# Output projection of the short convolution: one pair of tiles plain, seven pairs by seven products of half blocks

### What does this kernel compute?

```python
def short_conv_mixer(h, conv_buf, w_in, w_conv, w_out):
    b_g, c_g, v, z = jnp.split(h @ w_in, 4, axis=-1)
    ...
    y = b_g * conv * jax.nn.silu(z)
    return y @ w_out, padded[:, -(CONV_WIDTH - 1):]
...
xp = xp + gate_p * rms_norm(op, g_post[l])
```

### What was edited?

The first pair of output tiles is computed plainly in four parts of half blocks, the first two of which need only the upper half of `y`. The other seven pairs use seven products of 24 matmuls each. Their mixed blocks of `y` are made on VectorE and ScalarE at the start, over the space of `X` and `tiles`. VectorE takes over the weights' low parts from GpSimd. The scaled results go to memory, and `X` and `tiles` are loaded around the end of the last pair. The last tile of `y` is written straight to `tiles`.

```diff
+        TH2, TL2 = at("t_hi_out", xo, [P, 4, HK, HALF], F32R), at("t_lo_out", bo, [P, KT, 2, HALF], F32R)
+        BH, BL = (at(f"b12_{n}", xo + i * HK * HALF, [P, HK, HALF], F32R) for i, n in enumerate(("hi", "lo")))
...
-            load_w(Chunk(W_COUT))
-            load_w(Chunk(W_COUT + 1))
-            park_y(m)
-            sp.wait_ge(y_parked, 32 * KT)
-            sp.dma_start(B1[:, 12 * T:], y_park[:, 12 * T:]).then_inc(x_landed[3], 16)
-            sp.wait_ge(w_used, W_COUT)
-            sp.dma_start(X[:, :], x_in).then_inc(x1_back, 16)
-            sp.wait_ge(w_lo_ready, W_COUT)
+            sp.wait_ge(w_lo_ready, operand(m, 0, 5).at(1))
+            load_part(UNITS, 2, WR[:, 1, :], raw_landed[1])
+            load_part(UNITS + 1, 2, RA21[:, :], a21_landed)
+            load_part(UNITS + 1, 3, RS1[:, :], a21_landed)
+            sp.wait_ge(w_lo_ready, operand(m, 0, 6).at(1))
+            load_part(UNITS + 1, 3, RA22[:, :], a22_landed)
+            sp.wait_ge(w_used, operand(m, 0, 6).at(1))
+            sp.dma_start(B1[:, 12 * T:15 * T], y_park[:, 12 * T:15 * T]).then_inc(x_landed[3], 16)
+            for i, (unit, part) in enumerate(((UNITS, 1), (UNITS, 3), (UNITS + 1, 0), (UNITS + 1, 1))):
+                sp.wait_ge(w_lo_ready, W_PLAIN + i + 1)
+                load_part(unit, part, WR[:, i % 2, :], raw_landed[i % 2])
...
+            def park_pair(q):
+                v = pair_unit(q)[1]
+                for j in range(2):
+                    sp.wait_ge(co["scaled"][j], q + 1)
+                    for a, src in enumerate(((C11, C12), (C21, C22))[j]):
+                        c = (2 * q + j) * T + a * HALF
+                        sp.dma_start(y_park[:, c:c + HALF], src[v][:, :]).then_inc(y_parked, 16)
+            def x_back(g):
+                c = slice(4 * g * T, 4 * (g + 1) * T)
+                sp.dma_start(X[:, c], x_in[:, c]).then_inc(x_landed[g], 16)
...
+            for g, idx in enumerate((1, 2)):
+                sp.wait_ge(w_used, pair_operand(PAIRS - 1, idx).at(1))
+                x_back(g)
+            load_w(Chunk(W_KV))
+            load_w(Chunk(W_KV + 1))
+            park_pair(PAIRS - 2)
+            sp.wait_ge(w_used, pair_operand(PAIRS - 1, 4).at(1))
+            sp.wait_ge(y_parked, 32 * (KT - 1) + 64 * (PAIRS - 1))
+            b1_back(0, 4)
+            b1_back(4, 8)
+            x_back(2)
+            sp.wait_ge(w_used, pair_operand(PAIRS - 1, 6).at(1))
+            b1_back(8, 12)
+            x_back(3)
+            b1_back(12, 14)
+            park_pair(PAIRS - 1)
+            sp.wait_ge(y_parked, 32 * (KT - 1) + 64 * PAIRS)
+            b1_back(14, 16)
...
+            def plain_part(c, banks, blocks, first, ready):
+                pe.wait_ge(w_hi_ready, c.at(1))
+                for (hi, lo), bank, halves_ready in zip(blocks, banks, ready):
+                    for k in range(HK):
+                        if k % (HK // 2) == 0:
+                            pe.wait_ge(y_ready, halves_ready[k // (HK // 2)])
+                        for x in (hi, lo):
+                            pe.matmul(PS[:, bank, 0:HALF], WH[:, c.slot, k * P:(k + 1) * P], x(k),
+                                      start=(first and k == 0 and x is hi), stop=False, skip_group_check=True)
+                pe.wait_ge(w_lo_ready, c.at(1))
+                for (hi, lo), bank in zip(blocks, banks):
+                    for k in range(HK):
+                        last = pe.matmul(PS[:, bank, 0:HALF], WL[:, c.slot, k * P:(k + 1) * P], hi(k),
+                                         start=False, stop=(not first and k == HK - 1), skip_group_check=True)
+                last.then_inc(w_used, 1)
+            pe.wait_ge(u_done, KT)
+            pe.wait_ge(part_evac, evacuated(UNITS - 2, "c21"))
+            B12 = [lambda k: BH[:, k, :], lambda k: BL[:, k, :]]
+            plain_part(Chunk(W_PLAIN), (0, 1), (B11, B12), True, ((1, 2), (3, 4)))
+            plain_part(Chunk(W_PLAIN + 1), (2, 7), (B11, B12), True, ((1, 2), (3, 4)))
+            plain_part(Chunk(W_PLAIN + 2), (0, 1), (B21, B22), False, ((5, 7), (6, 8)))
+            plain_part(Chunk(W_PLAIN + 3), (2, 7), (B21, B22), False, ((5, 7), (6, 8)))
...
+            U_1, U_2, U_3, U_4 = mixed_out(0, 0, 0), mixed_out(1, 1, 1), mixed_out(2, 0, 1), mixed_out(3, 1, 0)
+            def pair_products(q):
+                n, u, before = pair_unit(q)
+                a, b, c = (0, 1, 2) if u else (3, 4, 5)
+                if q == 1:
+                    pe.wait_ge(z_ready, KT)
+                elif q == 2:
+                    for j in range(2):
+                        pe.wait_ge(co["evac"][j], 1 + BEGUN)
+                else:
+                    pe.wait_ge(co["evac"][0], q - 1 + BEGUN)
+                product(pair_operand(q, 0), *B11, a, True, False)
+                pe.wait_ge(part_evac, evacuated(before, "c12"))
+                if q == 1:
+                    pe.wait_ge(t_lo, 7)
+                product(pair_operand(q, 1), *U_1, c, True, False)
+                pe.wait_ge(part_evac, evacuated(before, "c21"))
+                if q == 1:
+                    pe.wait_ge(t_lo, 8)
+                product(pair_operand(q, 2), *U_2, b, True, False)
+                pe.wait_ge(part_copied, copied_to(n, "p1"))
+                product(pair_operand(q, 3), *B21, a, False, True)
+                pe.wait_ge(part_evac, evacuated(n, "u2"))
+                if q == 1:
+                    pe.wait_ge(t_lo, 9)
+                product(pair_operand(q, 4), *U_3, b, False, False)
+                pe.wait_ge(part_copied, copied_to(n, "p5"))
+                product(pair_operand(q, 5), *B22, c, False, True)
+                pe.wait_ge(part_evac, evacuated(n, "u3"))
+                if q == 1:
+                    pe.wait_ge(t_lo, 10)
+                product(pair_operand(q, 6), *U_4, b, False, True)
...
+            for q in range(1, PAIRS):
+                pair_products(q)
+            column_rstd(co["sq_used"], PAIRS, 1)
...
+            y_high(0, 1, 0)
+            y_high(0, 1, 1)
             silu(KT - 1)
-            round_w(Chunk(W_COUT))
-            round_tiles(None, y_hi, W_COUT - 1)
-            def project_out(w0, s, ahead):
+            round_plain(0)
+            y_high(1, 0, 0)
+            y_high(1, 1, 0)
+            round_plain(1)
+            y_high(1, 0, 1)
+            y_high(1, 1, 1)
+            round_plain(2)
+            round_plain(3)
+            def mixed_out(kind, kh, a, raw):
+                act.wait_ge(t_raw, raw)
+                act.activation(TH2[:, kind, :, :], part_block(B1, kh, a), ACT.Copy).then_inc(t_hi, 1)
+            mixed_out(0, 0, 0, 8)
...
-            project_out(y_hi, y_ready, co, 0)
+            part_lo(Chunk(W_PLAIN + 1), WR[:, 1, :])
+            for h in range(2):
+                for a in range(2):
+                    y_low(1, a, h)
+            part_lo(Chunk(W_PLAIN + 2), WR[:, 0, :])
+            modulation(KT - 1)
+            dve.wait_ge(mod_done, ADA0 + KT)
+            scale_table(2 * KT, ("gpost", 0), 0.0)
+            step(dve.memset(ACC[:, :], 0.0))
+            dve.sem_inc(gain_ready, 1)
+            dve.wait_ge(y_ready, 8)
+            def mix_out(out, x, y):
+                dve.tensor_tensor(part_block(B1, *out), part_block(B1, *x), part_block(B1, *y), ALU.subtract).then_inc(t_raw, 1)
+                raws[0] += 1
+                dve.wait_ge(t_raw, raws[0])
...
+            mix_out((0, 0), (0, 1), (0, 0))
+            mix_out((0, 1), (1, 1), (0, 1))
+            part_lo(Chunk(W_PLAIN + 3), WR[:, 1, :])
+            mix_out((1, 1), (1, 1), (0, 0))
+            mixed_out(0, 0, 0, 6, 10)
+            part_sum(RS1[:, :], RA21[:, :], RS1[:, :], ALU.add, (a21_landed, UNITS * 32 + (A21_TURNS + 32)))
+            mix_out((1, 0), (1, 0), (1, 1))
+            part_lo(pair_operand(1, 0), RA11)
...
+            def pair_sums(q):
+                n, v, _ = pair_unit(q)
+                b, c = (1, 2) if v else (4, 5)
+                part_lo(pair_operand(q, 1), RS1[:, :])
+                if q == 1:
+                    mixed_out(1, 1, 1, 7, 11)
+                part_sum(RA21[:, :], RA11, RA21[:, :], ALU.subtract, (raw_landed[0], PART_TURNS + 16 * (n + 3)), (part_sums, summed(n, 1)))
+                part_sum(RA11, RS1[:, :], RA11, ALU.subtract, (part_sums, summed(n, 3)), (w_lo_ready, pair_operand(q, 1).at(1)))
+                part_lo(pair_operand(q, 2), RA11)
+                pair_add(q - 1, 0)
+                pair_samples(q - 1, 0)
+                part_lo(pair_operand(q, 3), RA12)
+                part_sum(RA12, RA12, RA11, ALU.subtract, (part_sums, summed(n, 2)), (w_lo_ready, pair_operand(q, 3).at(1)))
+                if q == 1:
+                    mixed_out(2, 0, 1, 8, 11)
+                dve.wait_ge(w_used, pair_operand(q, 2).at(1))
+                dve.wait_ge(part_copied, copied_to(n, "p1"))
+                if q == 1:
+                    dve.wait_ge(z_ready, KT)
+                else:
```

(168 more changed lines are left out.)

95 lines of the change are left out of this document (70 added, 25 removed).

### Where does the old version spend its time?

The page is one execution under the profiler, slowest core; times in us unless marked ns, Lnnn a source line. Parts: engine busy times, 40 slices in busy tenths (PEclk is TensorE's granted clock), DMA queues, the critical chain, the costliest instruction groups (busy, mean ns, idle before and its releaser), DMA issues.

```text
span 2233.1 us, 42941 instructions
## 1 busy us (share of the span) xinstructions
PE 2098.3 (94%) x16472; PEld 1932.5 (87%) x16472; DVE 1084.6 (49%) x1703; ACT 712.4 (32%) x1045; POOL 363.9 (16%) x163
## 2 busy tenths in 40 slices
PE   6789999999999999899987999996999989989995
PEld 4679999999999999899977999996888855569995
DVE  2687777777777777422277510025444332232224
ACT  3233333333333333322254333332444421122221
POOL 0100000000000000333322333332122200003332
PEclk9899999999999999999998999998999999999997
DMA  9945556655656566622213122225221357742224
GB/s 359 394 157 204 197 194 200 203 200 179 211 194 203 184 208 232 229 80 85 85 57 142 66 76 85 77 83 184 76 86 58 112 186 221 236 140 85 84 76 103
DMA packets 109609, 347.78 MB, mean 156 GB/s; under 512 B 12082, under 2 KB 16306, under 8 KB 108146
## 3 DMA queue, kind: packets, MB, share of 16 engines
q1 hardware_dynamic: 108402, 344.66, 45.5%
q0 software_dynamic: 1152, 2.36, 0.6%
HBM read 327.15 MB, written 19.82 MB: 155 GB/s over the span
## 4 chain that ended last, share of the span: by engine, by line
PE 59%; issue 24%; POOL 5%; DMA 5%; SPq 3%; DVE 3%; ACT 1%; POOLq 0%; DVEq 0%; ACTq 0%
PE ps L654 21%; PE ps L658 10%; PE ps L589 6%; POOL w_lo L551 5%; PE ps L627 3%; PE ps L596 3%; PE ps L850 2%; PE ps L865 2%; DMA s<-adastream 2%; PE ps L881 2%; PE ps L1010 2%; PE ps L979 2%; PE ps L938 1%; SPq L484 1%; SPq L487 1%
## 5 line engine op out<-in xcount | busy, mean ns | idle before, releaser
L551 POOL TENSOR_TENSOR w_lo<-w_raw,w_hi 128x1024 fp32r<-128x1024 f32 (+1 forms) x151 | 356.6, 2362 | 1838.2 <-ACT w_hi L1059 1838.2
L589 PE MATMUL ps<-operand_hi,w_hi 128*128 128x288 f32 (+1 forms) x1728 | 472.5, 301 | 26.5 <-DVE operand_lo L1415 22.4
L589 PE MATMUL ps<-operand_lo,w_hi 128*128 128x288 f32 (+1 forms) x1728 | 470.5, 298 | 0.0
L589 PEld LDWEIGHTS ps<-operand_hi,w_hi 128*128 128x128 f32 (+1 forms) x1728 | 328.0, 190 | 29.9 <-issue 20.0
L1059 ACT ACTIVATE w_hi<-w_raw 128x1024 fp32r<-128x1024 f32 (+1 forms) x151 | 156.4, 1036 | 548.0 <-PE ps L596 431.4
L589 PEld LDWEIGHTS ps<-operand_lo,w_hi 128*128 128x128 f32 (+1 forms) x1728 | 327.9, 190 | 0.1
L654 PE MATMUL ps<-t_hi,w_hi 128*128 128x288 f32 x992 | 274.4, 302 | 5.3 <-DVE c_v L1563 2.8
L654 PE MATMUL ps<-t_lo,w_hi 128*128 128x288 f32 x992 | 267.9, 296 | 0.0
L596 PE MATMUL ps<-operand_hi,w_lo 128*128 128x288 f32 (+1 forms) x1728 | 246.9, 295 | 0.0
L596 PEld LDWEIGHTS ps<-operand_hi,w_lo 128*128 128x128 f32 (+1 forms) x1728 | 235.1, 187 | 0.0
L1633 DVE TENSOR_TENSOR acc<-acc,tmp 128x576 f32<-128x576 f32 x32 | 76.5, 2389 | 303.5 <-ACT tmp L1179 303.5
(11 more groups left out here) (268 smaller groups left out, 3061.4 us busy)
## 6 DMA issues: line engine op xcount, KB each, us to landing
w_raw<-wstream SPq DMA_DIRECT2D x205, 512.0 KB, 3.4
ada_ring<-adastream SPq DMA_DIRECT2D x146, 512.0 KB, 4.2
a<-wstream SPq DMA_DIRECT2D x62, 512.0 KB, 5.0
ada_first_ring<-adastream SPq DMA_DIRECT2D x36, 512.0 KB, 9.7
s<-wstream SPq DMA_DIRECT2D x31, 512.0 KB, 5.7
page_t<-pages SPq DMA_DIRECT2D x48, 320.0 KB, 3.3
page_latent<-pages SPq DMA_DIRECT2D x56, 256.0 KB, 3.0
page_t_end<-pages SPq DMA_DIRECT2D x16, 320.0 KB, 3.5
```

What stands on the lines that cost most here:

```text
L551: pool.tensor_tensor(WL[:, n.slot, 0:width], WR[:, n.slot, 0:width], WH[:, n.slot, 0:width].bitcast(F32), ALU.subtract).then_inc(w_lo_read ...
L589: pe.matmul(PS[0:cols, 2 * p + a, 0:HALF], WH[:, c.slot, kk * cols:(kk + 1) * cols], x[:, k * T + a * HALF:k * T + (a + 1) * HALF], start= ...
```

### What were the times without the change?

| what | value |
|---|---|
| median of the runs | 2234.84 us |
| the profiled execution | 2234.94 us, span 2233.1 us |
| granted TensorE clock, mean | 0.972 of full speed |
| TensorE busy | 2098.3 us (94%), 16472 matmuls |
| VectorE busy | 1084.6 us (49%) |
| ScalarE busy | 712.4 us (32%) |
| GpSimd busy | 363.9 us (16%) |
| VectorE makes a low part of 128x1024 weights, mean of one | 1225 ns |
| GpSimd does the same, mean of one | 2362 ns |
| VectorE 128x576 add, scale, of the residual, mean of one | about 750 ns |

### What was expected?

TensorE was taken to bound the projection: -22.3 (fewer matmuls) - 15 (start) + 9 (first pair's wait) - 1 (end) = -29 us, so 2206 us. The range was 2196 to 2217 us, with 8 chances in 10.

### Did it help?

New time over old: 0.9893, so faster.

| | before | after |
|---|---|---|
| median of the runs | 2233.08 us (4 runs, 2230.14 to 2236.24) | 2210.14 us (4 runs, 2206.10 to 2210.78) |
| profiled execution, span | 2233.1 us | 2209.0 us |
| matmuls | 16472 | 16304 |
| VectorE / ScalarE / GpSimd busy | 1084.6 / 712.4 / 363.9 us | 1175.6 / 752.9 / 288.4 us |

Of the four runs before, three gave the 2234.84 us named at the start. The ratio to the kernel before is 0.9893, with a 95% interval of 0.9874 to 0.9913: 23 us faster. The changed kernel was measured a second time, on another chip: 0.9905 (0.9886 to 0.9923).

What follows compares the result with a forecast made beforehand.

Steps and rivals of the forecast that it cites:

- 168 matmuls fewer: Output projection: 192 + 7 x 7 x 24 = 1368 matmuls instead of 1536, at 132.6 ns each, worth 22.3 us.
- Cheaper start: Projection start: TensorE's 7.5 and 10.2 us of standing, 17.7 in all, shrink to 3 us, a gain of about 15.
- The first seven-product pair waits 9 us: VectorE's mixed blocks and low parts, about 24 us, outlast what the plain parts hide; TensorE waits about 9 us.
- TensorE full from the second pair on: Later pairs of the projection: VectorE has roughly 18 us of work per 22.3 us pair, so TensorE never waits.
- The rival in which VectorE and ScalarE hold each pair to 27 us: Seven pairs, chained by buffers, take 27 us each instead of 22.3 (+33 us), about 2239 us; no separate chance given.
- The end of the projection: Last accumulating add shrinks from 2.40 us beside GpSimd to 0.75 us, about 1 us gained.
- "The reloads ... should stay ahead of" the residual: Behind the projection: reloads, issued in the order the residual takes its tiles, stay ahead of it; no cost counted.

### Why the prediction held, and which of its terms were off

The kernel became 1.07% faster (ratio 0.9893, interval 0.9874 to 0.9913), 2233.1 to 2210.1 us. The main cause is that the output projection issues 168 matmuls fewer (1368 for 1536), and from the second seven-product pair on at a pace within about 1% of the old one, 134.2 ns a matmul for 132.6. With an eighth product of 24 matmuls put back into each of the seven pairs, and nothing else undone, the kernel took 2227.6 us beside 2230.8 us of the kernel before (ratio 0.9981), and the projection got 19.2 us longer.

The forecast was 2206 us within 2196 to 2217, faster; the measured 2210.1 lies inside. The gain was forecast as 29 us and came as 23. Term by term:

- **168 matmuls fewer, -22.3 us: right in mechanism.** The added product brought back 19.2 us of them. The rest fell into waits of the changed kernel: 0.29 us in each of the six later pairs, and about 1.3 us in plain parts and first pair.
- **Cheaper start, -15 us: the count failed, and the size came near by luck, as two errors partly cancelled.** The prediction added 7.5 us and 10.2 us of idle TensorE to 17.7. These are one idle time seen in two rows, that of the weight loads and that of the matmuls; the 10.2 us hold the 7.3 us ahead of the first matmul. The true idle time was 10.2 us. The matmuls of the old projection lasted a further 4.3 us beyond 1536 x 132.6 ns, which the prediction did not price; most of it lies behind the idle time, where the granted clock was 0.86 (905.1 to 930.0 us). Of these 14.5 us, 2.1 are left: 1.4 us ahead of the first matmul and 0.65 us of slack in the plain parts, so 12.4 us were won. With TensorE held until all of `y` was split, the projection ended 10.0 us later, which prices the early start by itself.
- **The first seven-product pair waits 9 us: near, 10.1 us, but not all of it is waiting.** It lasts 32.4 us where 168 matmuls take 22.3. TensorE stood idle 6.5 us; about 3.6 us are matmuls that ran slower, at a granted clock of 0.89. With VectorE's eight wide operations cut to an eighth it lasted 22.7 us. The operations were forecast at 3 us each and took 2.55.
- **TensorE full from the second pair on: nearly.** A pair takes 22.55 us, 0.27 us more than its matmuls, 1.6 us over six. The weights of the third product are a sum made by VectorE and then rounded by ScalarE, and arrive as TensorE asks. The rival in which VectorE and ScalarE hold each pair to 27 us did not come about; VectorE works 73% of this stretch (99.0 of 135.3 us), 16.5 us a pair where 18 were forecast.
- **The end of the projection, -1 us for a shorter last add: -2.0 us, cause in part open.** From the last product to the first matmul behind the norm it took 13.9 us for 15.9. The last add did shrink from 2.39 to 0.76 us, and TensorE's wait for it went from 4.3 to 3.1 us. But ScalarE had also rounded a weight chunk (1.06 us) ahead of its last square before the change and no longer does; no run separates the two.
- **"The reloads ... should stay ahead of" the residual, 0 us: this step failed, +5.5 us.** The reloads did stay ahead: VectorE waited for none of them. What was late was what queued with them. The last pair's stores took 15.5 us to land, where the pair before had 3.8 us, and the residual waited 5.2 us at its third low part, which is written over the stored buffers; behind that, ScalarE waited 7.6 us for the next weight chunk. The down projection of the latents stretched from 51.7 to 57.2 us. With those stores issued ahead of the last 2.9 MB of reloads it took 54.4 us, and ScalarE still waited 4.8 us for weights queued behind the same reloads; with two weight chunks moved ahead too it took 52.7 us. The kernel's time fell by 3.3 us against the changed kernel on the same chip, which is not clear of the noise; the stretch in the traces is what shows it. The prediction had asked only whether the data would be there to read, and not who else was in the queue.

The terms as measured are -22.3 - 12.4 + 10.1 + 1.6 - 2.0 + 5.5 = -19.5 us, the sum of the four cut stretches of the two traces (-19.5). The traces differ by 24.1 us; 4.6 us lie in stretches that the change does not touch, and were not explained by an experiment. Two profiles of the changed kernel differ by 6.2 us in the part behind the down projection alone (1046.5 and 1040.3 us), so such a difference is no sign of the change.

On the stores the Trainium skill, page "DMA: Bandwidth & Descriptors", section "Queues, rings and completion order", says that a transfer's semaphore increment lands only after every earlier write of that DMA engine. This case is in line with it: stores of 144 KB landed in 3.8 us with two 512 KB loads issued just ahead of them, and in 15.5 us behind six reloads of 6.5 MB. No run here shows whether it was the increment or the stores' own data that came last.

### What carries over to other kernels?

When fewer matmuls are bought with work on VectorE, price two places by themselves: the steady stretch, where the matmuls saved counted almost in full with VectorE busy 73% of the time (0.27 us lost of 22.55 a pair), and the first use, where all mixed operands are made at once (10 us of 22 given back). Idle time that stands in the weight-load row and in the matmul row of one line is one idle time, not two. When results leave through memory and other data return at the same moment, list what shares the queue in order of issue: small stores that free a buffer, and the next weights, go ahead of bulk reloads that are needed later (here that took 4.5 us off the stretch behind).

### What did the runs show of the hardware?

With stores and weights issued ahead of the last reloads, the DMA queue moved 391 to 457 GB/s in 13 of the 16 slices of 1.25 us between 1096.3 and 1116.3 us, and the 144 KB stores still took 11.0 us to land. With the stores behind the reloads it moved 406 to 442 GB/s in the ten slices from 1096.3 to 1108.8 us. The order of issue moved the waits, and the bytes were the same.

VectorE's add of two 128x576 tiles took 2.40 us on average in the projection before, where GpSimd made a low part at the same time, and 0.75 us (median) in the projection after, where GpSimd stood still. One such pair of instructions from before; GpSimd's ends at 940.41 us, the add at 941.03 us:

```profile
938.02 2.39 POOL L551 TENSOR_TENSOR w_lo<-w_raw,w_hi 128x1024 fp32r<-128x1024 f32 x1 [3.91 <-ACT w_hi L1059]
938.58 2.45 DVE L1633 TENSOR_TENSOR acc<-acc,tmp 128x576 f32<-128x576 f32 x1 [9.14 <-ACT tmp L1179]
```

This agrees with the Trainium skill, "GPSIMD Engine Reference", section "1. Specifications", which has the two engines share their interfaces to SBUF, the on-chip memory, and contend for them when a VectorE instruction has two inputs there. So taking the weights' low parts from GpSimd cost VectorE 1.22 us a chunk, but made its adds cheaper.

TensorE's granted clock was 0.89 over the first seven-product pair with its 6.5 us of idle time, and 1.00 over the same pair with the mixing cut to an eighth and the idle time gone. Of the 10.1 us that the pair gives back, about 3.6 us are therefore clock and not waiting (an estimate: 10.1 less the 6.5 us of idle time).
